# Reading the moving operand of three-pass products from the last column to the first

## The diff under test

Inside `three`, the output and both parts of the moving operand are handed to the matmul with their columns turned round: a step of -1 element along the last axis, from the last column. Output and moving operand are turned together, so each result column lands where it did. The stationary operand is left as it was, and so are all matmuls outside `three`.

```diff
                 def three(o, pairs, start=True, last=True, mm=None):
 
-                    n = len(pairs)
+                    n, o = len(pairs), o[:, ::-1]
                     for i, ((a, al), (b, bl)) in enumerate(pairs):
+                        b, bl = b[:, ::-1], bl[:, ::-1]
                         for j, (s, m) in enumerate(((a, b), (a, bl), (al, b))):
                             mm = pe.matmul(o, s, m, start=start and i == 0 and j == 0,
                                            stop=last and i == n - 1 and j == 2, skip_group_check=True)
```

## The program it belongs to

```python
D_MODEL = 1024; SEQ = 512; DEPTH = 2; D_FF = 4 * D_MODEL

def hybrid_layer(x, ...):
    h = rms_norm(x, g_mix_pre)
    proj = h @ w_in
    (c_q, c_kv, k_rope, q_swa, k_swa, v_swa, q_sb, k_sb, v_sb, gate_logits) = jnp.split(proj, SPLIT_POINTS, axis=-1)
    o_a = mla_branch(...) @ w_o_mla
    o_b = swa_branch(...) @ w_o_swa
    o_c = stick_breaking_branch(...) @ w_o_sb
    gates = jax.nn.sigmoid(gate_logits + b_gate).reshape(B, S, 3, D)
    mixed = gates[:, :, 0] * o_a + gates[:, :, 1] * o_b + gates[:, :, 2] * o_c
    x = x + rms_norm(mixed @ w_out, g_mix_post)
    h = rms_norm(x, g_mlp_pre)
    u = jnp.square(jax.nn.relu(h @ w_up))
    return x + rms_norm(u @ w_down, g_mlp_post)
```

## Baseline

| what | before |
|---|---|
| time, median of 3 runs | 1749.39 us (1747.77 to 1751.75) |
| time of the profiled execution | 1751.44 us |
| its span | 1749.6 us |
| PE (matmul) busy | 1719.1 us, 98% |
| PEld (weight load) busy | 1448.8 us, 83% |
| DVE busy | 1087.7 us, 62% |
| ACT busy | 852.9 us, 49% |
| POOL busy | 146.8 us, 8% |
| mean DMA rate | 87 GB/s |
| mean granted TensorE clock | 0.996 of full speed |

### Profiler output for the unedited kernel

The page is one execution under the profiler, slowest core; times in us unless marked ns, Lnnn a source line. Parts: engine busy times, 40 slices in busy tenths (PEclk is TensorE's granted clock), DMA queues, the critical chain, the costliest instruction groups (busy, mean ns, idle before and its releaser), DMA issues.

```text
span 1749.6 us, 21889 instructions
## 1 busy us (share of the span) xinstructions
PE 1719.1 (98%) x8638; PEld 1448.8 (83%) x8638; DVE 1087.7 (62%) x1492; ACT 852.9 (49%) x1203; POOL 146.8 (8%) x140
## 2 busy tenths in 40 slices
PE   8999999999999999999999999999999999999997
PEld 6888878888898888888888888888888988888886
DVE  7887876675557534354587777866654665343545
ACT  7576666665445423221466755666544453232223
POOL 0111221111200000000001111211111000000000
PEclk9999999999999999999999999999999999999999
DMA  4221112222342222322321211122224222332222
GB/s 154 67 71 64 60 55 73 73 73 75 119 145 73 86 99 97 100 99 98 109 91 64 76 61 61 61 69 67 71 84 158 83 97 88 99 99 98 98 97 73
DMA packets 47638, 152.36 MB, mean 87 GB/s; under 512 B 5296, under 2 KB 9776, under 8 KB 47536
## 3 DMA queue, kind: packets, MB, share of 16 engines
q1 hardware_dynamic: 45520, 147.02, 25.4%
q10 hardware_dynamic: 2016, 3.94, 0.6%
HBM read 146.75 MB, written 4.19 MB: 86 GB/s over the span
## 4 chain that ended last, share of the span: by engine, by line
PE 83%; issue 6%; DVE 5%; ACT 3%; POOL 1%; DMA 1%; SPq 0%; ACTq 0%; DVEq 0%; POOLq 0%
PE bank L554 77%; PE bank L559 3%; PE bank L808 1%; PE bank L859 1%; DVE w_lo L1555 1%; POOL mix L2267 1%; DMA x<-in_x 1%; ACT w_hi L1011 1%; DVE hf L1602 0%; DVE x L1611 0%; ACT dn L1068 0%; DVE fb L1801 0%; ACT dn L1066 0%; PE bank L658 0%; DVE of L1674 0%
## 5 line engine op out<-in xcount | busy, mean ns | idle before, releaser
L554 PE MATMUL bank<-h_hi,w_hi 128*128 128x512 f32 (+1 forms) x1224 | 478.0, 391 | 6.7 <-DVE h_lo L1590 4.2
L554 PE MATMUL bank<-h_lo,w_hi 128*128 128x512 f32 (+1 forms) x1224 | 472.6, 386 | 0.0
L554 PE MATMUL bank<-h_hi,w_lo 128*128 128x512 f32 (+1 forms) x1224 | 472.3, 386 | 0.0
L1011 ACT ACTIVATE w_hi<-raw 128x1024 fp32r<-128x1024 f32 (+2 forms) x269 | 271.0, 1012 | 220.4 <-DMA raw<-in_w 219.9
L1555 DVE TENSOR_TENSOR w_lo<-raw,w_hi 128x1024 fp32r<-128x1024 f32 (+2 forms) x269 | 316.8, 1181 | 65.1 <-ACT w_hi L1011 58.4
L554 PEld LDWEIGHTS bank<-h_hi,w_hi 128*128 128x128 f32 x1224 | 230.8, 189 | 57.7 <-DVE h_lo L1590 6.7
L554 PEld LDWEIGHTS bank<-h_hi,w_lo 128*128 128x128 f32 x1224 | 230.5, 188 | 47.1
L554 PEld LDWEIGHTS bank<-h_lo,w_hi 128*128 128x128 f32 x1224 | 230.8, 189 | 44.8 <-issue 1.4
L554 PE MATMUL bank<-u_hi,w_hi 128*128 128x512 f32 (+1 forms) x560 | 208.0, 371 | 0.0
L554 PE MATMUL bank<-u_hi,w_lo 128*128 128x512 f32 (+1 forms) x560 | 207.7, 371 | 0.0
L554 PE MATMUL bank<-u_lo,w_hi 128*128 128x512 f32 (+1 forms) x560 | 207.7, 371 | 0.0
(11 more groups left out here) (259 smaller groups left out, 2755.5 us busy)
## 6 DMA issues: line engine op xcount, KB each, us to landing
raw<-in_w SPq DMA_DIRECT2D x251, 512.0 KB, 3.2
x<-in_x SPq DMA_DIRECT2D x16, 256.0 KB, 3.6
side_raw<-in_w SPq DMA_DIRECT2D x6, 512.0 KB, 4.9
x_spill<-x ACTq DMA_DIRECT2D x8, 256.0 KB, 2.2
x<-x_spill SPq DMA_DIRECT2D x8, 256.0 KB, 3.3
out_y<-x SPq DMA_DIRECT2D x8, 256.0 KB, 2.1
raw<-in_w SPq DMA_DIRECT2D x8, 192.0 KB, 2.4
raw<-in_w SPq DMA_DIRECT2D x8, 128.0 KB, 2.3
```

What stands on the lines that cost most here:

```text
L554: mm = pe.matmul(o, s, m, start=start and i == 0 and j == 0, stop=last and i == n - 1 and j == 2, skip_group_check=True)
L1011: act.activation(chunk_in(gc, w_hi, side_hi)[:, 0:w], chunk_in(gc, raw, side_raw)[:, 0:w], ACT.Copy)\
```

## Expected

TensorE was taken to bound the kernel, through the distance between starts of full-width products; backward columns costing the same as forward ones gave 1749.4 + 0 = 1749 us. Predicted 1750 us, range 1744 to 1810.

## On the chip

Change in run time: +1.9%.

The changed kernel takes 1783.28 us (median of 4 runs, 1781.95 to 1785.60), the kernel before in the same comparison 1750.14 us: slower, ratio 1.0187 with a 95% interval of 1.0174 to 1.0199, 33 us.

What follows compares the result with a forecast made beforehand.

Steps and rivals of the forecast that it cites:

- The forecast with the most chance: Whole kernel: turning the columns leaves the time within 0.2%, at 1750 us; chance 0.6.
- slower: Whole kernel: the change makes it slower, within a range reaching to 1810 us; chance 0.35.
- 5.7 us per nanosecond: Full-width products of the three-pass line: every nanosecond more per product would add 5.7 us, 0.33%, to the kernel.
- The step that failed: Three-pass products in `three`: a backward column costs what a forward one does, so the change adds 0 us.
- 1749.4 + 0 us: Whole kernel: the time before plus nothing for the turned columns, 1749 us.
- The prediction's conclusion: Moving operand in SBUF: a backward run meets the same 16-byte lines, so by the skill's rule nothing changes, 0 us.
- TensorE sets the end: Where the change acts: the chain of waits gives PE 83% and the three-pass line alone 77% of the span.
- the distance between starts: Full-width products on PE: pipelined, so the 0.227 us between starts sets the time, not the 389 ns record.
- No wait, load, byte or clock moved: Whole kernel: the change adds or removes no instruction, byte or wait; weight load stays 188 ns, clock 0.996.
- 1300 us for four groups of full-width products: Three-pass line: 5736 instructions x 0.2267 = 1300 us of the span, in accord with 77% x 1749.6 = 1347 us.
- The prediction's rival: Three-pass line: ungrouped backward columns at half rate double its 1347 us, kernel about 3100 us; a third, smaller losses included.

## Afterwards

### Why the prediction was right in its range and wrong in its likeliest case

**Main cause.** The moving operand is read downwards through memory, from each group of 16 bytes to the one below. A full-width product of 512 columns then starts 233.3 ns after the one before instead of 226.7 ns, 16 cycles of 2.4 GHz more, and the products of the three-pass line take 90% of the span. With only the read turned the kernel took 1782.99 us, ratio 1.0186, as with the whole change; with only the write turned it took 1750.88 us, ratio 1.0003. With the write forward again, turning the order of groups of four columns (16 bytes) gave 1784.05 us, and turning the four columns inside each group 1750.57 us.

**Where the range held.** It went from 1744 to 1810 us and the time was 1783.28. The forecast with the most chance, 0.6, was no change at 1750 us, and that was wrong; slower had 0.35. No row gave the size of a loss: 1810 us is 60 us over the forecast, which at the prediction's 5.7 us per nanosecond is 11 ns per product, and nothing it had read led to that number. That the time lies inside is owed to the width of the range and not to a mechanism that was foreseen.

**The step that failed.** The prediction took a column read backward to cost what one read forward does, which made its sum 1749.4 + 0 us. The term was mis-sized: the trace gives 5976 full-width products that became 33.5 us longer together, 5.6 ns each, and 1248 products of 256 columns that became 1.6 us shorter together. The mean is below the steady 6.7 ns for two reasons: among the first ten or so products after a break, many forward ones were slower too, 228 to 236 ns, and the few distances over 300 ns, which hold a wait, came to 32.1 us after against 34.6 before.

**Lines of 16 bytes.** With the columns turned inside groups of 16 bytes the kernel took 1750.57 us; with the same groups in descending order it took 1784.05 us. The kernel places its tiles at multiples of 64 bytes, so such a group is one aligned line of 16 bytes. The Trainium skill, SBUF — State Buffer, section on the two separate sides of SBUF, says that consecutive accesses to one 16-byte line run at full bandwidth. The trace agrees with that for the order inside a line. The prediction's conclusion, that a backward read costs nothing since it meets the same lines, doesn't follow from the rule, which says nothing of the order in which the lines come; the measurement decides.

**What was right.** TensorE sets the end, the distance between starts is what counts and not the length of the record, and each nanosecond more per product adds about 6 us (the prediction had 5.7, from 5736 of the 5976 full-width products): 5.6 ns times 5976 is 33.5 us, against 33 measured. No wait, load, byte or clock moved: the time outside PE's busy time was 30.5 us before and 29.6 us after.

**An agreement that was chance.** The prediction found its 1300 us for four groups of full-width products in accord with the line's 77% of the span, 1347 us. The two don't count the same. From each start to the next, all products of that line take 1570 us, 90% of the span (1380.0 at full width, 155.7 at 256 columns, 34.0 in smaller ones), and the chain of waits puts a part of that under other headings, such as the 6% of "issue".

**The rival.** The prediction's rival, backward columns that go at half the rate, would have given about 3100 us and was far off. The loss is 16 cycles in a product of 512 columns and none in one of 256, so it isn't a lower rate per column.

**What stays open.** Why 512 columns cost 16 cycles more and 256 columns 4 fewer. It isn't the place where a product begins: with the upper half read first, and with groups of 64 columns in descending order, the kernel took 1751.91 and 1750.33 us. A simple collision with the load of the next stationary operand would have shrunk when the second and third pass used 64 instead of 128 stationary columns (a load of 0.13 us instead of 0.19), but the backward distance of full-width products stayed at 233.3 ns. That doesn't clear the load, since with the narrow load the forward distance rose from 226.7 to 229.5 ns, and for products of 256 columns reading backward turned from 1.7 ns quicker to 3.5 ns slower than forward. How the read of the moving operand and the weight load share their way to memory is not settled by these runs.

### What to carry to other kernels

Where TensorE is busy 98% of the span, look at the distance between the starts of neighbouring matmuls to the nanosecond: a few nanoseconds times some thousand products are a per cent or two. Let the moving operand be read upwards, in products of 512 columns at least, where the cost was seen; if an order of columns has to be turned in such a product, turning the write was free here (ratio 1.0003) while turning the read was not (1.0186). Coarse permutations of the read, halves exchanged (1.0005) or blocks of 64 columns in descending order (1.0001), were free as well.

### What the runs showed of the hardware that was not expected

- Forward products with fp32r operands start every 226.7 ns for 512 columns and every 120 ns for 256, which at 2.4 GHz is 32 cycles more than there are columns in both. With half the stationary columns in two of three passes the products of 256 columns got quicker, 116.4 ns, but the full-width ones slower: their distances wandered between 224 and 236 ns with a mean of 229.5, and the kernel took 1758.84 us in its one run instead of 1750.45. The even rhythm of 226.7 ns is a property of the sequence, not a floor of each product, since some followed after 224.
- Backward, the distance of full-width products is an even 233.3 ns with either load, while products of 256 columns, beside the full load, go through a pattern of four, about 116, 118, 117 and 122 ns.
- Here a forward product was slowed when the ones ahead of it were read backward. `add` issues single matmuls that the change doesn't touch. Its 16 full-width products with `sp_hi` as the moving operand, which open the stick-breaking correction, follow projections of `three`, yet the next matmul starts 238 to 239 ns after them where it was 226 to 227; with the write alone turned it is 226 to 227 again.
